# Layer norms of a two-block transformer kernel: GpSimd subtracts the mean of seven of eight chunks

**Profile.** One profiled execution on the slowest core, in us unless ns is written; L12 is line 12 of the kernel. 1 busy time (PEld: TensorE's weight loads), 2 busy tenths in 40 slices (PEclk: granted clock), 3 DMA queues, 4 the chain that ended last, 5 costly groups with the idle time before them and its releaser, 6 DMA issues.

```text
span 3377.1 us, 45365 instructions
## 1 busy us (share of the span) xinstructions
PE 3294.4 (98%) x16398; PEld 2741.3 (81%) x16398; DVE 1417.4 (42%) x2417; ACT 1371.1 (41%) x2193; POOL 1476.3 (44%) x1111
## 2 busy tenths in 40 slices
PE   8999999999999999999999999999999999999999
PEld 7888877888888888887788888887888888887777
DVE  3421466642204622145666222273465266234533
ACT  4322445542224522233655222265355255444552
POOL 5544434145443455444323554445454454353323
PEclk9999999999999999999999999999999999999999
DMA  4422221022322222222201322232221221231111
GB/s 169 148 96 91 94 69 65 24 93 94 99 94 82 94 93 99 94 88 82 69 32 57 106 99 93 88 134 90 79 69 63 79 78 64 81 137 64 55 57 63
DMA packets 77767, 289.12 MB, mean 86 GB/s; under 512 B 8624, under 2 KB 8752, under 8 KB 76336
## 3 DMA queue, kind: packets, MB, share of 16 engines
q1 hardware_dynamic: 75744, 275.77, 24.4%
q10 hardware_dynamic: 1872, 11.27, 0.9%
HBM read 280.72 MB, written 6.29 MB: 85 GB/s over the span
## 4 chain that ended last, share of the span: by engine, by line
PE 91%; DVE 4%; ACT 3%; issue 1%; POOL 0%; ACTq 0%; DVEq 0%; POOLq 0%
PE ps L2032 17%; PE ps L2034 17%; PE ps L2033 17%; PE ps L2573 2%; PE ps L2104 2%; PE ps L2106 2%; PE ps L2105 2%; PE ps L2587 2%; PE ps L2142 2%; PE ps L2143 2%; PE ps L2141 2%; PE ps L2512 1%; PE ps L2514 1%; PE ps L2513 1%; PE ps L2693 1%
## 5 line engine op out<-in xcount | busy, mean ns | idle before, releaser
L595 POOL TENSOR_TENSOR w_lo<-raw,w_hi 128x512 fp32r<-128x512 f32 x1028 | 1380.4, 1365 | 1622.5 <-ACT w_hi L660 1622.4
L2032 PE MATMUL ps<-x_hi,w_hi 128*128 128x512 f32 x2544 | 1015.0, 399 | 1.2 <-DVE b_q L1797 1.0
L2034 PE MATMUL ps<-x_hi,w_lo 128*128 128x512 f32 x2544 | 991.4, 390 | 0.0
L2033 PE MATMUL ps<-x_lo,w_hi 128*128 128x512 f32 x2544 | 990.6, 389 | 0.0
L660 ACT ACTIVATE w_hi<-raw 128x1024 fp32r<-128x1024 f32 x514 | 541.4, 1055 | 969.6 <-PE ps L2034 493.5
L2032 PEld LDWEIGHTS ps<-x_hi,w_hi 128*128 128x128 f32 x2544 | 478.1, 188 | 108.6 <-issue 9.7
L2033 PEld LDWEIGHTS ps<-x_lo,w_hi 128*128 128x128 f32 x2544 | 478.2, 188 | 104.5 <-issue 8.7
L2034 PEld LDWEIGHTS ps<-x_hi,w_lo 128*128 128x128 f32 x2544 | 477.7, 188 | 100.7
L1362 DVE TENSOR_TENSOR T<-T,ps 128x512 f32<-128x512 f32 x66 | 45.4, 687 | 477.5 <-PE ps L2034 469.0
L615 POOL TENSOR_TENSOR square_parts<-T,square_parts 128x512 fp32r<-128x512 f32 (+1 forms) x71 | 87.5, 1234 | 254.9 <-ACT square_parts L1032 254.9
L2141 PE MATMUL ps<-h_hi,w_hi 128*128 128x512 f32 (+1 forms) x440 | 153.2, 348 | 0.0
(11 more groups left out here) (345 smaller groups left out, 5137.7 us busy)
## 6 DMA issues: line engine op xcount, KB each, us to landing
raw<-in_weights SPq DMA_DIRECT2D x514, 512.0 KB, 3.3
Y<-in_x_t SPq DMA_DIRECT2D x1, 2048.0 KB, 8.0
mem_split<-norm_hi ACTq DMA_DIRECT2D x2, 1024.0 KB, 3.9
mem_split<-norm_lo ACTq DMA_DIRECT2D x2, 1024.0 KB, 5.9
mem_hi<-mem_split ACTq DMA_DIRECT2D x2, 1024.0 KB, 7.7
mem_lo<-mem_split ACTq DMA_DIRECT2D x2, 1024.0 KB, 10.4
out_t<-Y SPq DMA_DIRECT2D x8, 256.0 KB, 2.2
mem<-in_mem_t SPq DMA_DIRECT2D x1, 1024.0 KB, 13.8
```

What stands on the lines that cost most here:

```text
L595: ins = pool.tensor_tensor(g.wl[:, k, part], g.raw[:, k, part], g.wh[:, k, part], ALU.subtract)
L2032: mm(out, wh[:, c], xh[:, kc, :], start=kc == 0, stop=False)
L2033: mm(out, wh[:, c], xl[:, kc, :], start=False, stop=False)
L2034: ins = mm(out, wl[:, c], xh[:, kc, :], start=False, stop=kc == DC - 1)
```

**Timings so far.**

| | before |
|---|---|
| median of 3 runs | 3379.77 us (3378.97 to 3380.9) |
| profiled execution: its own time | 3378.9 us |
| its span in the profile | 3377.1 us |
| PE (TensorE) busy | 3294.4 us, 98% |
| POOL (GpSimd) busy | 1476.3 us, 44% |
| DVE (VectorE) busy | 1417.4 us, 42% |
| ACT (ScalarE) busy | 1371.1 us, 41% |
| chain that ended last, by engine | PE 91%, DVE 4%, ACT 3%, issue 1% |

**Reference program.**

```python
def layer_norm(x, g, b):
    mu = jnp.mean(xf, axis=-1, keepdims=True)
    var = jnp.mean(jnp.square(xf - mu), axis=-1, keepdims=True)
    return ((xf - mu) * lax.rsqrt(var + LN_EPS) * g + b).astype(x.dtype)

for i in range(DEPTH):                                   # DEPTH = 2
    x = layer_norm(ALPHA * x + 0.5 * swiglu(x, ...), ...)   # norm 4i
    x = layer_norm(ALPHA * x + token_mix(x, ...), ...)      # norm 4i + 1
    x = layer_norm(ALPHA * x + 0.5 * swiglu(x, ...), ...)   # norm 4i + 2
    x = layer_norm(ALPHA * x + ple_gate(x, p), ...)         # norm 4i + 3
# a second block with attention over memory tokens follows
```

**Change tried.** For norms 0 to 6 VectorE subtracts the mean from chunk 0 alone, and then writes the negated mean once to a tile in SBUF, `T[:, 0, half]`. GpSimd adds that tile to chunks 1 to 7. In GpSimd's program, the first half's seven additions stand in front of the low parts of two units (`norm_unit(n)` and the next), and the second half's stand behind them. `norm_unit(n)` is unit 1 of the next stage behind an even norm and unit 2 behind an odd one. Norm 7 is as before.

```diff
+def norm_unit(n):
+    return BASE[("mix0", "in1", "ple0", "in2", "mix1", "in3", "ple1")[n]] + 1 + n % 2
+
+def centred(n, half, j):
+    return 14 * n + 7 * half + j if n < 7 else 14 * 7 + 8 * half + j + 1
...
 def pool_program(nc, pool, g, T):
...
+    def centre(n, half):
+        pool.wait_ge(s.mean_out, 2 * n + half + 1)
+        for j in range(1, DC):
+            y = g.Y[:, j, HALVES[half]]
+            pool.tensor_tensor(y, y, g.T[:, 0, HALVES[half]], ALU.add).then_inc(s.centre_done, 1)
+
+    def norm_low(at, n):
+        u = norm_unit(n)
+        low_many(at, u)
+        centre(n, 0)
+        low_many(u, u + 2)
+        centre(n, 1)
+        return u + 2
...
     for m in range(DEPTH):
+        at = norm_low(at, 4 * m)
         for n in range(NT):
...
+        for n in range(4 * m + 1, min(4 * m + 4, 7)):
+            at = norm_low(at, n)
...
 def act_program(nc, act, g, T):
...
-        act.wait_ge(s.centre_done, by_half(n, half, 1))
+        if n < 7:
+            act.wait_ge(s.mean_out, 2 * n + half + 1)
+        else:
+            act.wait_ge(s.centre_done, centred(n, half, 1))
...
 def dve_program(nc, dve, g, T):
...
             for j in range(2):
                 centre(half, j)
+            if n < 7:
+                total, _ = norm_bank(g, n, half)
+                v.tensor_scalar(g.T[:, 0, HALVES[half]], total, -1.0 / D, None, ALU.mult).then_inc(s.mean_out, 1)
...
         def centre(half, j):
-            if j < DC:
+            if j < (1 if n < 7 else DC):
...
-                    .then_inc(s.centre_done, 1)
+                    .then_inc(s.first_done if n < 7 else s.centre_done, 1)
...
         def scaled(half, j):
-            dve.wait_ge(s.centre_done, by_half(n, half, j))
+            if n < 7 and j == 0:
+                dve.wait_ge(s.first_done, 2 * n + half + 1)
+            else:
+                dve.wait_ge(s.centre_done, centred(n, half, j))
```

More of the change, by code:

```diff
@@ L209, in build @@
             silu_done gated_done hhi_done hlo_done y_done ylate_done late_mm ysum_done sq_done sqsum_done stat_done
-            var_done std_done centre_done norm_done x_done xhi_done xlo_done mean_sq osig_done rsq_done rsum_done xsum_done mem_sq mem_sum mem_stat mem_std mem_rms dve_link act_link out_landed
+            var_done std_done mean_out first_done centre_done norm_done x_done xhi_done xlo_done mean_sq osig_done rsq_done rsum_done xsum_done mem_sq mem_sum mem_stat mem_std mem_rms dve_link act_link out_landed
             ph_done pl_done sig_done proj_evac cvs_done z_done
```

**Effect.** The edit cost 0.58% of the run time.

The changed kernel takes 3399.47 us (median of 4 runs, 3399.15 to 3400.68) against 3380.09 us before: 19.4 us slower, ratio 1.0058, 95% interval 1.0041 to 1.0076.

A forecast was written before the change was run, and what follows sets the result against it. TensorE was taken to bound the kernel. Even norms losing 12.4 us and odd norms giving back 3.6 made +9 us, plus 2 us for the clock: 3391 us, range 3379 to 3404.

The forecast's parts named there:

- The late start: Even norms: additions delay unit 1's low part, TensorE starts about 3.6 us late; 3.1 us lost each, 12.4 for four.
- The clock: TensorE's new 3.6 us gap at even norms could drop its clock, as at norm 3; 2 us added.
- The odd norms: Only unit 2 is held back, wanted later; fewer VectorE instructions give back perhaps 1.2 us each, 3.6 for three.
- The strongest way to the other side: Lighter VectorE lets even norms catch up within the half; seven norms gain about 1.2 us each, 3371 us; faster: 0.12.

**Why the prediction was right in direction and range, and too low.**

**The main cause.** The kernel became 19.4 us slower mainly because, behind the four even norms, GpSimd now has two things to make that TensorE waits for, and makes the seven additions (4.9 us) before the low part of the weight unit without which TensorE cannot start the next stage. TensorE waited 14.7 us for those four low parts, where it had not waited before. With the change at the odd norms alone the kernel took 3383.94 us, 4.8 us above the kernel before, so the even norms carry about 15 of the 19.4 us.

**The late start: right.** The forecast let TensorE start 3.6 us late at an even norm and lose 3.1 us there, because the second half's statistics, ScalarE's square of the mean and the last x_lo of the half move with it. It started 3.8 us late. With TensorE kept busy in the gap by discarded matmuls, so that only the lateness is left, the square came at 383.77 us at norm 0 and the last x_lo at 386.98 us, against 383.4 and 387.2 forecast, and the even norms lost 2.8 us on the mean, 11.1 for four against 12.4 forecast. Seven additions took 4.89 us where 4.6 was estimated.

**The clock: the mechanism right, the size wrong.** The forecast allowed 2 us for a clock that falls behind the new idle stretch. It fell at all four even norms, at norm 0 to 0.50 for about 6 us. With 30 discarded matmuls in each gap the granted clock stayed at 1.00 and the kernel took 3394.32 us, 5.2 less. The stretches of TensorE at the even norms, from its last matmul ahead of a norm's tiles to the last matmul of those tiles, gave back 6.9 us. That is the term that was mis-sized most at the even norms, by about 5 us.

**The odd norms: wrong.** The forecast gave back 1.2 us at each odd norm, 3.6 us in all, because VectorE, which is on the path there, has fewer instructions; it knew one wait for VectorE, of 1.1 us at norm 1. The odd norms lost 4.0 us. The step took VectorE's instructions away and left the others at their length. But the additions push GpSimd's two low parts, four instructions in a row, onto VectorE's late sums and products, and those went from 0.42 us (0.66 us for one) to between 1.02 and 1.37 us. With GpSimd waiting until these sums were done the kernel took 3397.22 us, the sums took 0.42 us and the odd norms gained 0.2 us. This also bounds the benefit that was claimed: freed of the collision it was 0.35 us at norms 1 and 5 and a loss of 0.5 us at norm 3, not 1.2 each. At norm 3 VectorE itself stands idle for ScalarE ahead of these products, 1.37 us in the kernel before and 1.52 us with GpSimd waiting, so fewer instructions on VectorE could give little there.

The Trainium skill, in "SBUF — State Buffer", section "Who interferes with whom", says that a VectorE instruction with two inputs in SBUF contends with a GpSimd instruction that reads SBUF, and one with at most one such input, outside two modes that use both ports, does not. By that rule GpSimd's low parts would hold up the sums and not the scaling, which reads one input from PSUM. The traces agree: under the low parts a sum of 128x256 took 1.37 us instead of 0.42, and the scaling 0.49 us as against 0.48 before. A step of the variance with one input in SBUF stretched too when low parts lay over it, from 0.29 to 1.16 us; whether it ran in one of the two modes no run shows. DMA traffic is not the cause: none ran beside the stretched sums of norm 1 (DMA share 0.00), and with GpSimd held back they took 0.42 us.

**The sum.** Forecast: 12.4 + 2 - 3.6, +11 us. Measured on the stretches: 11.1 (late start) + 6.9 (clock) + 4.0 (odd norms) = 22.0, of which the span shows 20.8. The two wrong terms erred to the same side, by 4.9 and 7.6 us; that the time still fell into the range is owed to its width, 13 us above the forecast. The strongest way to the other side, the even norms catching up within the half, did not happen: TensorE's waits for x_lo did fall from 7.7 to 1.5 us, but only because it came later (where it started on time they were 10.9 us); the statistics of the second half moved with the late start and slow clock, and at norm 0 the last x_lo of the half came at 389.33 instead of 384.13 us.

**A better order does not rescue it.** With the low part ahead of the additions TensorE starts on time and the kernel takes 3394.19 us; with GpSimd also held still at the odd norms, 3388.30. The rest is late chunks at the even norms, 1.9 us each (seen with the low part first and TensorE kept busy, when the kernel took 3391.13 us), and the clock that falls when TensorE waits for them. Whichever of its two jobs GpSimd does second is late.

**What to carry to other kernels.**

Work moved to an engine off the critical path stands in that engine's queue in front of what others wait for: write down the first thing its next instructions release, and when it is wanted. Then look at what the displaced instructions will now lie beside; GpSimd's two-input work over VectorE's two-input work made the latter three times as long. An idle stretch of TensorE costs itself and, where the clock falls behind it, more again: here 2.8 us of late start a norm and 1.5 to 2.5 us of clock. Price both.

**What the runs showed of the hardware.**

- Under back-to-back GpSimd instructions of 128x512, VectorE's tensor_tensor of 128x256 with both inputs in SBUF took 1.27 to 1.37 us instead of 0.42, and a tensor_scalar from SBUF to SBUF 1.16 instead of 0.29. GpSimd itself hardly slowed: 5.34 against 5.06 us for four.
- The cost of the fallen clock varied with the same code: between the change and the kernel that differs only at the odd norms, norms 4 and 6 cost 1.3 and 1.2 us more, and norm 0 1.1 less. At norms 4 and 6 the clock stayed at 0.50 for twice as long there, at norm 0 for half as long.
- Discarded matmuls in the gap held the clock at 1.00 at all four even norms, and the tiles behind them began no more than 0.1 us later than without.
